# Joined edits to a five-layer transformer kernel: matmul order, scores one pair ahead, and work moved between VectorE and ScalarE

**Profiler page.** The page is one execution under the profiler, slowest core; times in us unless marked ns, Lnnn a source line. Parts: engine busy times, 40 slices in busy tenths (PEclk is TensorE's granted clock), DMA queues, the critical chain, the costliest instruction groups (busy, mean ns, idle before and its releaser), DMA issues.

```text
span 1785.4 us, 26312 instructions
## 1 busy us (share of the span) xinstructions
PE 1694.6 (95%) x9272; PEld 1432.7 (80%) x9272; DVE 1153.0 (65%) x1954; ACT 929.5 (52%) x1502; POOL 213.1 (12%) x249
## 2 busy tenths in 40 slices
PE   7999999999999987999998899998799999799998
PEld 6889988887788865698887698887598888579887
DVE  6676545456677768775566666557765665875665
ACT  5462354544545455654445654447754446565443
POOL 3004520100000005230002000003100000510000
PEclk9999999999999997999999999999899999899999
DMA  8440036546455452355664256654176665235662
GB/s 279 133 142 1 1 110 185 179 128 211 143 188 179 151 182 83 112 184 188 188 188 153 62 183 190 189 158 130 32 235 190 190 190 153 78 128 180 188 189 81
DMA packets 158511, 270.26 MB, mean 151 GB/s; under 512 B 15244, under 2 KB 42331, under 8 KB 158427
## 3 DMA queue, kind: packets, MB, share of 16 engines
q1 hardware_dynamic: 156907, 263.35, 47.5%
q0 software_dynamic: 1504, 5.79, 0.9%
q10 hardware_dynamic: 16, 0.00, 0.0%
HBM read 268.04 MB, written 1.07 MB: 151 GB/s over the span
## 4 chain that ended last, share of the span: by engine, by line
PE 84%; DVE 8%; ACT 5%; issue 2%; POOL 1%; DMA 0%; DVEq 0%; SPq 0%; ACTq 0%
PE p_AC L2503 11%; PE p_AC L2505 11%; PE p_AC L2504 11%; PE p_UP L2503 6%; PE p_UP L2505 6%; PE p_UP L2504 6%; PE p_TP L2536 5%; PE p_UP L2536 5%; PE p_TP L2570 3%; PE p_UP L2537 3%; PE p_TP L2537 3%; ACT t_lg L1517 1%; PE p_AC L1149 1%; PE p_UP L1137 1%; PE p_AC L1151 1%
## 5 line engine op out<-in xcount | busy, mean ns | idle before, releaser
L2009 DVE TENSOR_TENSOR t_wl<-t_raw,t_wh 128x1024 fp32r<-128x1024 f32 (+2 forms) x521 | 607.1, 1172 | 460.8 <-ACT t_wh L1407 458.2
L1407 ACT ACTIVATE t_wh<-t_raw 128x1024 fp32r<-128x1024 f32 (+2 forms) x525 | 529.6, 1015 | 573.3 <-PE p_AC L2505 263.4
L2503 PE MATMUL p_AC<-t_wh,t_uTh 128*128 128x512 f32 (+1 forms) x612 | 241.4, 394 | 9.4 <-DVE t_uTl L2196 3.9
L2505 PE MATMUL p_AC<-t_wh,t_uTl 128*128 128x512 f32 (+1 forms) x612 | 239.7, 392 | 0.0
L2504 PE MATMUL p_AC<-t_wl,t_uTh 128*128 128x512 f32 (+1 forms) x612 | 239.5, 391 | 0.0
L2503 PE MATMUL p_UP<-t_wh,t_hT 128*128 128x512 f32 (+2 forms) x544 | 214.2, 394 | 4.4 <-DVE t_hT L2054 4.4
L2505 PE MATMUL p_UP<-t_wh,t_hT 128*128 128x512 f32 (+2 forms) x544 | 210.4, 387 | 0.0
L2504 PE MATMUL p_UP<-t_wl,t_hT 128*128 128x512 f32 (+2 forms) x544 | 210.4, 387 | 0.0
L2536 PE MATMUL p_TP<-t_hT,t_wh 128*128 128x512 f32 x384 | 144.4, 399 | 0.0
L2536 PE MATMUL p_UP<-t_hT,t_wh 128*128 128x512 f32 x384 | 144.0, 398 | 0.0
L2503 PEld LDWEIGHTS p_AC<-t_wh,t_uTh 128*128 128x128 f32 x612 | 115.8, 189 | 34.7 <-DVE t_uTl L2196 8.0
(11 more groups left out here) (346 smaller groups left out, 2807.5 us busy)
## 6 DMA issues: line engine op xcount, KB each, us to landing
t_raw<-in_w_up SPq DMA_DIRECT2D x128, 512.0 KB, 4.1
t_raw<-in_w_down SPq DMA_DIRECT2D x128, 512.0 KB, 4.2
t_raw<-in_w_in SPq DMA_DIRECT2D x72, 512.0 KB, 3.7
t_raw<-in_w_up SPq DMA_DIRECT2D x88, 256.0 KB, 4.2
t_raw<-in_a_w_in SPq DMA_DIRECT2D x24, 512.0 KB, 3.6
t_raw<-in_w_down SPq DMA_DIRECT2D x44, 256.0 KB, 3.2
t_raw<-in_a_w_out SPq DMA_DIRECT2D x16, 512.0 KB, 3.6
t_raw<-in_b_w_in SPq DMA_DIRECT2D x12, 512.0 KB, 3.7
```

What stands on the lines that cost most here:

```text
L1407: A_(wh[:, c % SPL, 0:size(c)], raw[:, c % RAW, 0:size(c)], ACT.Copy).then_inc(high_done, 1)
L2009: V.tensor_tensor(wl[:, c % SPL, 0:n], raw[:, c % RAW, 0:n], wh[:, c % SPL, 0:n].bitcast(F32), ALU.subtract).then_inc(split_done, 1)
L2503: M(outs[t], a_hi, w_hi[:, k, :], start=first and k == 0, stop=False)
L2505: ins = M(outs[t], a_lo, w_hi[:, k, :], start=False, stop=last and k == ch.nk - 1)
```

**Old kernel.**

| what | value |
|---|---|
| median of 3 runs | 1790.59 us (1790.21 to 1791.16) |
| the profiled execution | 1787.31 us, its span 1785.4 us |
| TensorE (PE) busy | 1694.6 us (95%), 9,272 matmuls |
| VectorE (DVE) busy | 1153.0 us (65%) |
| ScalarE (ACT) busy | 929.5 us (52%) |
| chain that ended last | PE 84%, DVE 8%, ACT 5% |
| mean granted TensorE clock | 0.981 of full speed |
| matmuls of `use_wide` | 768 of 512 columns (L2536), 768 of 256 (L2537) |
| TensorE busy in 700 to 745 us, and its clock | 37.78 of 45 us, 0.82 |
| TensorE busy in 1,240 to 1,290 us, and its clock | 40.94 of 50 us, 0.90 |

**Reference program.**

```python
# first block: h = h + mixers(h), then
up = causal_dwconv(rmsnorm(h, norm_ffn) @ w_up, ffn_conv_w)      # 3 taps, width 2 x 2816
h = h + (silu(up[..., :2816]) * up[..., 2816:]) @ w_down
h = rmsnorm(h, norm_final)
# then four layers
x = x + mixer(rms_norm(x, norm_mix[i]))
x = x + square(relu(rms_norm(x, norm_mlp[i]) @ w_up[i])) @ w_down[i]   # width 4096

# dsa mixer
score = einsum('bqh,bqhs->bqs', w_idx, relu(q_idx @ k_idx))      # 8 index heads, causal
_, sel = top_k(score, 64)                                        # 64 keys for each query
p = softmax(rms_norm(q) @ rms_norm(k)[sel] * scale + bias)       # 16 heads of 64
# mla mixer: q and k are of width 96 = 64 + 32 (rotated), both normalised
p = softmax(rope(rms_norm(q)) @ rope(rms_norm(k)).T * scale)
```

**Modification.** The edits are these:

- `use` and `use_wide` issue their matmuls in another order: in `use` the two token tiles alternate, and in `use_wide` four matmuls of 512 columns are followed by four of 256.
- In all four attention cores TensorE issues the scores of pair i + 1 at step i.
- In the top-k layers each of the two tiles waits for its own instructions in `take_eight`; the sums of squares of the first query half are accumulated by ScalarE in 16 activations, and ScalarE copies the keys.
- In the latent layer ScalarE copies the transposed queries, and VectorE rotates the last quarter behind the first minima and sums it two steps later.
- The last pass of the first feed-forward is done in two halves, and its first convolution in two parts.
- The 24 small columns of the first block are formed with the weights as stationary operand and transposed back.

```diff
+            replaced = [0, 0]
+
             def take_eight():
+                found = [0, 0]
                 for t in range(NT):
                     cols = slice(0, P) if t == 0 else slice(P, 3 * P)
-                    last = V.max(max8[:, 8 * t:8 * t + 8], SC[:, cols])
-                link(last)
+                    dve.wait_ge(sem("dve_chain"), replaced[t])
+                    found[t] = counted(V.max(max8[:, 8 * t:8 * t + 8], SC[:, cols]))
                 for t in range(NT):
                     cols = slice(0, P) if t == 0 else slice(P, 3 * P)
-                    last = V.match_replace(SC[:, cols], max8[:, 8 * t:8 * t + 8], SC[:, cols], TAKEN)
-                link(last)
+                    dve.wait_ge(sem("dve_chain"), found[t])
+                    replaced[t] = counted(V.match_replace(SC[:, cols], max8[:, 8 * t:8 * t + 8], SC[:, cols], TAKEN))
 
...
-                link(V.tensor_tensor(SC, SC, cmask[:, :], ALU.add))
+                replaced[:] = [counted(V.tensor_tensor(SC, SC, cmask[:, :], ALU.add))] * NT
                 take_eight()
                 rests(q1, 2, 3)
-                take_eight()
-                upto(dve, "kt_ps", SI[layer] + 1)
-                V.tensor_scalar(slot(3, S), acc(2, S), gains[:, gk:gk + 1], None, ALU.mult).then_inc(sem("kc_ps"), 1)
-                take_eight()
-                half_sums_dve(dve, V, link, q0, 0)
-                take_eight()
-                take_eight()
-                take_eight()
+                for _ in range(5):
+                    take_eight()
                 half_norm_dve(dve, V, layer, 0)
                 take_eight()
                 half_sums_dve(dve, V, link, q1, 1)
                 take_eight()
+                dve.wait_ge(sem("dve_chain"), replaced[1])
                 link(V.tensor_scalar(AM, SC, -2.0e38, NEG, ALU.is_gt, ALU.mult))
                 V.tensor_tensor(AM, AM, cmask[:, :], ALU.add).then_inc(sem("am_ready"), 1)
...
-        def query_copy_dve(dve, V, j):
-
-            upto(dve, "q3_done", j + 1)
+        def query_copy_act(act, A_, j):
+
+            upto(act, "q3_done", j + 1)
             src = (AC[:, 2 * COLS:4 * COLS], AC[:, 2 * COLS:4 * COLS], TP[:, :], AC[:, 0:2 * COLS])[j]
-            V.tensor_scalar(feature_quarter(MQ, j), src[0:QK3, :], gains[0:QK3, g_c3:g_c3 + 1], None, ALU.mult)\
+            A_(feature_quarter(MQ, j), src[0:QK3, :], ACT.Copy, scale=gains[0:QK3, g_c3:g_c3 + 1])\
                 .then_inc(sem("q3c_done"), 1)
...
-            query_rope(0)
-            query_sums(0)
-            query_rope(1)
-            query_copy_dve(dve, V, 0)
-            query_sums(1)
-            query_rope(2)
-            query_copy_dve(dve, V, 1)
-            query_sums(2)
-            query_rope(3)
+            for j in range(3):
+                query_rope_dve(dve, V, link, q, j)
+                query_sums_dve(dve, V, link, q, j)
...
                 if j >= 2:
+                    query_copy_act(act, A_, j - 2)
                     upto(act, "cq_in", j - 1)
                 w = 4 * QK3
                 read_block(q[j], lambda t: Q3[:, t * 1536 + j * w:t * 1536 + (j + 1) * w], w, lat_ss[:, 0:2],
                            split_next=False,
                            square=lambda t: (W3[j % 2][:, w * t:w * t + w], bank(gid(q[j]), t, w)))
-            highs(out0, 0, 2)
+            query_copy_act(act, A_, 2)
...
+                    if n == 2 and i == 1:
+                        query_copy_act(act, A_, 3)
...
                     if n % 3 != 1 and PAIRS <= i < PAIRS + 2:
-                        highs(blocks["out"][0], i - PAIRS + 2, i - PAIRS + 3)
+                        c = i - PAIRS + (2 if n % 3 == 0 else 0)
+                        highs(blocks["out"][0], c, c + 1)
+                if n == 2:
+                    highs(blocks["out"][0], 2, 4)
...
                     if not nxt:
-                        for k in range(4):
-                            high(dn + k)
+                        high(dn)
+                        high(dn + 1)
                     act.wait_ge(conv_step, j * 3 + 3 * (b + 1))
                     A_(slot(0, 512), slot(0, 512), ACT.Silu).then_inc(gate_done, 1)
+                    if not nxt:
+                        high(dn + 2)
+                        high(dn + 3)
+                        for half in range(2):
+                            act.wait_ge(prod_done, j + (b + 1) + half)
+                            A_(uTh[:, half, :], slot(1, S, half * S), ACT.Copy).then_inc(uh_done, 1)
+                        return
...
             highs(blk_gv[0], 0, 1)
+            accumulated(act, blk_small)
+            A_(small_rows, bank(gid(blk_small), 0, S)[0:24, :], ACT.Copy).then_inc(sem("g_exp"), 1)
             silu_square(2)
             highs(blk_gv[0], 1, 4)
-            read_block(blk_small, lambda t: gx[:, t, :], 24, r_tok, split_next=False)
+            upto(act, "gt_done", 4)
+            for t in range(NT):
+                last = A_(gx[:, t, :], bank(gid(blk_small), 1)[:, 24 * t:24 * t + 24], ACT.Copy, scale=r_tok[:, t:t + 1])
+            last.then_inc(blk_free(gid(blk_small)), 1)
...
-                        if j:
-                            upto(act, "hn_in", 3 * SI[layer] + 2)
+                        if kind == 0 and j == 0:
+                            read_block(b["q"][j], halves(0, j), COLS, r_tok, split_next=False)
+                            evacuated(act, b["q"][j])
+                            for t in range(NT):
+                                for h in range(8):
+                                    n = 8 * t + h
+                                    last = A_(q_squares[:, t, 64 * h:64 * h + 64], tok(0)[:, t, 64 * h:64 * h + 64],
+                                              ACT.Square, accum_out=hss[:, n:n + 1])
+                            last.then_inc(sem("ls_done"), 1)
+                            return
+                        if kind == 0:
+                            upto(act, "ls_done", 2 * lb + 1)
...
+                        upto(act, "kt_ps", SI[layer] + 1)
+                        gk = g_ak + lb
+                        A_(slot(3, S), acc(2, S), ACT.Copy, scale=gains[:, gk:gk + 1]).then_inc(sem("qc_done"), 1)
...
+                            link(pool.tensor_scalar(hss[:, lo:hi], hss[:, lo:hi], 1.0 / 64, EPS, ALU.mult, ALU.add))
+                        else:
+                            upto(pool, "hn_in", HN[layer][n])
...
+            def counted(ins):
+
+                chain[0] += 1
+                ins.then_inc(sem("dve_chain"), 1)
+                return chain[0]
...
+                                query_rope_dve(dve, V, link, blocks["q"], 3)
...
+                    if n == 2 and i == 2:
+                        query_sums_dve(dve, V, link, blocks["q"], 3)
...
+                def conv_tiles(j, tiles, signal, between=None):
+
+                    for tap in (2, 1, 0):
+                        d = 2 - tap
+                        for k in tiles:
+                            src = TP[:, k * S:(k + 1) * S - d]
+                            tile = 2 * j + (k // 2) * 22 + k % 2
+                            w = fc[:, tap, tile:tile + 1]
+                            if tap == 2:
+                                last = V.tensor_scalar(cv[:, k, :], src, w, None, ALU.mult)
+                            else:
+                                last = V.scalar_tensor_tensor(cv[:, k, d:S], src, w, cv[:, k, d:S],
+                                                              ALU.mult, ALU.add)
+                        if signal:
+                            last.then_inc(conv_step, 1)
+                            dve.wait_ge(conv_step, 3 * (b + j) + 3 - tap)
+                        else:
+                            link(last)
+                        if tap == 1 and between is not None:
+                            between()
+
+                def last_body():
+                    j = n - 1
+                    tail = c0 + 8 * j + 4
+
+                    def product(half):
+                        cols = slice(half * S, (half + 1) * S)
+                        V.tensor_tensor(slot(1, S, half * S), slot(0, S, half * S), slot(0, S, 512 + half * S), ALU.mult)\
+                            .then_inc(prod_done, 1)
+
+                    def low(half):
+                        dve.wait_ge(uh_done, b + n + half)
+                        V.tensor_tensor(uTl[:, half, :], slot(1, S, half * S), uTh[:, half, :].bitcast(F32), ALU.subtract)\
+                            .then_inc(ul_done, 1)
+
+                    rest(tail)
+                    dve.wait_ge(ut_done, b + n)
+                    conv_tiles(j, (0, 1), True)
+                    conv_tiles(j, (2,), False)
+                    dve.wait_ge(gate_done, b + n)
+                    product(0)
+                    conv_tiles(j, (3,), False, lambda: low(0))
+                    product(1)
+                    rest(tail + 1)
+                    low(1)
+                    rest(tail + 2)
+                    rest(tail + 3)
...
```

(125 more changed lines are left out.)

52 lines of the change are left out of this document (23 added, 29 removed).

**Outcome.** The kernel now needs 1.2% less time.

The changed kernel takes 1769.18 us (median of 4 runs, 1767.29 to 1770.22), the kernel before 1790.4 us beside it. The ratio is 0.9884, with a 95% interval of 0.9867 to 0.9901, or about 21 us less. The two profiled executions differ by 17.7 us in their spans (1785.4 and 1767.7 us); the one of before lies near the fast end of its runs (1787.16 to 1791.16 us).

What follows compares the result with a forecast made beforehand. The prediction took TensorE to bound the kernel, saturated in the feed-forwards and held by VectorE in the mixers. Its terms, 5 + 6 + 4 + 6 + 3 + 1 = 25 us, gave 1,766 us, range 1,748 to 1,782 us.

Steps and rivals of the forecast that it cites:

- the first feed-forward: Halving its last pass was to save 3 of the 3.9 us that TensorE waited for its low parts.
- The scores one pair ahead: In the four attention cores, a shorter fill: 6 us counted of a 10.9 us wait for the normalisation.
- its rival: Scores issued ahead wait for minima and hold back transposes: 1 us in some 30 steps, 30 us, 1,796 us; slower had 0.04.
- The two selecting layers: A 1,024-column reduction, the key copy and some waits leave VectorE's chain up to the mask: 3 us a layer, 6 us.
- The latent layer: Four query copies of 1,024 columns leave VectorE: 5 us at about 1.22 us each, of which 4 counted.
- Equal widths grouped: In the feed-forwards, up to 0.014 us on each of 768 matmul pairs, some 10 us; half counted, 5 us.
- alternating the token tiles: Alternated token tiles in the matmul order of `use`: nothing was counted.
- The small columns: The changed forming of the first block's 24 small columns was to give 1 us.

**Why the time came out near the forecast, and where the sum was wrong.**

The prediction was 1,766 us (1,748 to 1,782) and 1769.18 us was measured, 21 us less than before where 25 were forecast. The total is near in part by luck: the terms that make it up are not those of the sum, and their errors cancel. The main cause of the outcome is that TensorE waits less for VectorE in the first feed-forward. Its two waits there fell by 4.9 us (3.28 to 0.22 us and 3.86 to 2.06 us); in the traces these parts became 4.1 us shorter, 5.3 where the clock is alike; and with these edits alone taken back the kernel took 1778.74 us, 9 us more by the medians and 4.9 us in the profiled executions. At like clock that is the largest single share, and not the whole: of the 17.7 us between the profiled executions before and after, the latent attention core has 5.4 (about half of it the clock's, as told below), the two selecting layers 4.8 net, the four feed-forward loops 2.5 and the window core 1.1. The 9 us overstate it: they hold 6.8 us at half clock, told of next, that the kernel before did not have.

The prediction gave 3 us to the first feed-forward, for the wait of 3.9 us before its last pass. That wait fell only to 2.1 us. What it left out is the convolution of the first pass: TensorE waited 3.28 us there for VectorE, and 0.22 us after. It also left out what can stand behind such waits: with the edits taken back, TensorE left the first wait at half clock, with 0.43 us a matmul and not 0.23. The kernel before left the same wait at the full clock (0.23), so this is a part of the 9 us and not of the 21. The Trainium skill, page "TensorE: Matmul & The Clock Gate", section "Terms", puts the penalty of throttled time at that time multiplied by one minus the granted ratio, so half of it at half clock. The traces come near this where TensorE is busy throughout: of two traces with the same code up to the gate sums, the one with 6.8 us more at half clock took 3.0 us more there, 0.44 for each. In the attention cores it depends on the core: in the latent one 6.8 us more at half clock cost the same code 2.6 us, 0.39 for each, while seven stretches of selecting cores, first minimum to last value, took 28.51 to 28.55 us with anything from 3.4 to 9.1 us at half clock, and an eighth 29.61 us with 11.8.

The scores one pair ahead were to give 6 us over four cores, and this step failed. With them back in their step the kernel took 1769.85 us, the same within the intervals. They shorten the window core by 0.5 to 1.1 us (32.0 us before, 30.9 to 31.5 in the five traces that have them at like clock), and the latent core is 2.4 us longer without them; but in each selecting layer, from the first minimum to the last value, they cost 1.2 us (29.7 against 28.5). The order on TensorE is the one that the prediction named as its rival: the scores wait for the first minima, and the transposes of the second query half, whose input was ready 3.3 us earlier, stand behind them. The Trainium skill says, on the same page, under "Part 2: What happens when you issue a matmul", that matmuls stay in program order and only weight loads are pulled ahead; this trace agrees, since the transposes start 1.6 us behind the start of the scores. The rival's size, 30 us, was far too large: it strikes once in a core and not in every step. Nor is this order shown to be the whole cause: with the edits of the selecting layers alone put back and the scores still ahead, the same transposes start 3.0 us behind their input, and the stretch takes 28.5 us all the same. The loss shows only with both edits in place, and why stays open.

The two selecting layers were to give 3 us each by a shorter chain of VectorE up to the mask. The chain shrank from 18.4 to 15.3 us in both, as forecast. About 1.1 us of it is lost again behind the first minimum in each, so that the kernel with these edits taken back took 1772.96 us, 3.8 more and not 6. It is the same loss as the one just told of the scores, not a second one. Time at half clock does not explain it: the four traces with both edits take 29.64 to 29.68 us there with anything from 5 to 10 us at half clock, and with the scores alone put back it is 28.52 us with 9.

The latent layer was to give 4 us by four copies that leave VectorE. Its core shrank by 5.4 us, but only 1.3 came back when the copies and the rotation alone were put back, and 2.4 when the scores alone were. About half of the 5.4 us is the clock's: the core had 10.2 us at half clock before and 3.4 after, and in a trace where its changed code also ran with 10.2 us it took 35.7 us, 2.7 less than before (38.4) and 2.6 more than after (33.1). In the two traces with an edit put back it had none, so the 1.3 and the 2.4 us are too small, and what the copies alone give was not told apart.

Equal widths grouped in the feed-forward loops were to give 5 us. They gave 0.62 us in each of four loops, 2.5 in all: a pair went from 0.354 to 0.350 us, not to 0.347. That alternating the token tiles gives nothing held: the parts with only that edit differ by less than 0.1 us.

The small columns were to give 1 us for fewer and wider matmuls; taking them back gave 1770.31 us, 1.1 more and inside the intervals. The cause is another than forecast. In the old form TensorE's clock fell to 0.73 to 0.86 in the 25 us around them, in the new one it stays at 1.00. But the 1.4 us that the part up to the gate sums lost is taken back by 1.5 us behind them, so that in the two traces before and after nothing is left of this gain.

The rival that the clock alone makes half of the gain was tried in the kernel before, by filling two waits of TensorE in the selecting layers with 16 more matmuls each: 1790.21 against 1791.17 us. The clock rose in one of the two layers only, and there the core gave back 1.1 us; so in the selecting layers it does not make half. Over the whole run its share is larger. Traces with the same code in a part put it at 3.0 us up to the gate sums and 2.6 us in the latent core, and at 1.6 us against the changed kernel in front of the first down matmuls (97.69 us with 3.4 us at half clock, 96.08 without). From these and the 1.1 us I estimate that some 5 of the 17.7 us between the two profiled executions go with the clock.

**What to carry to other kernels.**

Before you size an edit, list every wait in the part that it touches: the wait that was left out of the sum, 3.3 us, was nearly as long as the one that was counted, 3.9 us. Work issued ahead can come to stand in front of work that is ready earlier, as the scores did here; look which semaphore each waits for, in each stage by itself. When several edits are joined, take each back alone and cut all traces at the same instructions: most parts that no edit touches agreed here to 0.1 us where the clock was alike (the first 120 us spread by 1.6 us and the window core by 0.6), when the medians of whole runs could tell only one edit apart. Compare the time at half clock in each part before you put a difference down to an edit.

**What the runs showed of the hardware.**

TensorE's clock fell without an idle gap. Between 85 and 110 us the kernel before is busy for 25.00 of 25 us, with 48 matmuls of 24 columns and 16 of 64, and the granted clock is 0.86; with 24 matmuls of 256 columns in their place it is busy for 23.45 us and the clock is 1.00.

Time at half clock is worth what the stage makes of it: 0.44 us for each us in the saturated part up to the gate sums, 0.39 in the latent core, and nothing that shows (28.51 to 28.55 us) in the selecting cores between 3.4 and 9.1 us.
